# Five tiles of a modulation product moved from TensorE in a mixer to VectorE in a feed-forward

**Profiler page.** How to read it: one execution, slowest core, us unless ns; L and a number is a source line. 1 busy time by engine, 2 the same in 40 slices (tenths; PEclk the granted TensorE clock), 3 DMA queues, 4 the chain that set the end, 5 groups by cost and what they waited for, 6 DMA issues and landing times.

```text
span 1844.2 us, 28969 instructions
## 1 busy us (share of the span) xinstructions
PE 1787.6 (97%) x9894; PEld 1445.1 (78%) x9894; DVE 753.7 (41%) x1423; ACT 904.8 (49%) x1410; POOL 1377.4 (75%) x811
## 2 busy tenths in 40 slices
PE   9989999999899999999999999999999999999997
PEld 7667888766788888777888877778888977778886
DVE  4465423483555555453112455441114655441112
ACT  6356444544644454555434445554446445654443
POOL 7348999447988869568888884678887894578884
PEclk9999999999999999999999999999999999999999
DMA  7987656588977746345665553346654563346561
GB/s 268 256 266 227 193 188 226 174 276 268 302 249 245 249 135 189 120 129 184 206 189 193 157 175 115 114 150 197 201 189 154 161 194 116 114 149 193 183 192 69
DMA packets 255124, 348.26 MB, mean 189 GB/s; under 512 B 21176, under 2 KB 153400, under 8 KB 255032
## 3 DMA queue, kind: packets, MB, share of 16 engines
q1 hardware_dynamic: 252624, 341.49, 58.1%
q10 hardware_dynamic: 2408, 5.57, 1.1%
HBM read 343.24 MB, written 1.64 MB: 187 GB/s over the span
## 4 chain that ended last, share of the span: by engine, by line
PE 87%; DVE 5%; ACT 2%; DMA 2%; SPq 1%; issue 1%; POOL 1%; DVEq 0%; ACTq 0%; POOLq 0%
PE bank L2354 23%; PE bank L2356 23%; PE bank L2355 22%; PE bank L2462 2%; PE bank L3048 2%; PE bank L2398 1%; PE bank L2397 1%; PE bank L2396 1%; PE bank L3038 1%; PE bank L2428 1%; PE bank L3087 1%; SPq L725 1%; PE bank L2705 1%; DMA raw<-in_l_w_in 1%; ACT wh L834 1%
## 5 line engine op out<-in xcount | busy, mean ns | idle before, releaser
L807 POOL TENSOR_TENSOR wl<-raw,wh 128x1024 fp32r<-128x1024 f32 x300 | 734.3, 2459 | 109.6 <-ACT wh L999 84.6
L2354 PE MATMUL bank<-wh,xh 128*128 128x512 f32 (+2 forms) x1614 | 636.5, 394 | 13.2 <-POOL wl L767 6.9
L2356 PE MATMUL bank<-wl,xh 128*128 128x512 f32 (+2 forms) x1614 | 622.0, 385 | 0.0
L2355 PE MATMUL bank<-wh,xl 128*128 128x512 f32 (+2 forms) x1614 | 620.5, 384 | 0.0
L766 POOL TENSOR_TENSOR wl<-raw,wh 128x512 fp32r<-128x512 f32 (+1 forms) x232 | 309.9, 1336 | 298.0 <-ACT wh L834 297.8
L999 ACT ACTIVATE wh<-raw 128x1024 fp32r<-128x1024 f32 x270 | 286.6, 1062 | 434.3 <-PE bank L2356 417.7
L834 ACT ACTIVATE wh<-raw 128x1024 fp32r<-128x1024 f32 (+2 forms) x268 | 276.5, 1051 | 186.7 <-PE bank L2356 101.2
L2354 PEld LDWEIGHTS bank<-wh,xh 128*128 128x128 f32 x1614 | 304.1, 188 | 80.0 <-issue 15.8
L2356 PEld LDWEIGHTS bank<-wl,xh 128*128 128x128 f32 x1614 | 304.0, 188 | 62.1
L2355 PEld LDWEIGHTS bank<-wh,xl 128*128 128x128 f32 x1614 | 304.8, 189 | 56.1
L767 POOL TENSOR_TENSOR wl<-raw,wh 128x512 fp32r<-128x512 f32 (+1 forms) x232 | 309.0, 1332 | 0.0
(11 more groups left out here) (390 smaller groups left out, 1978.8 us busy)
## 6 DMA issues: line engine op xcount, KB each, us to landing
raw<-in_w_ffn_in SPq DMA_DIRECT2D x264, 256.0 KB, 2.9
raw<-in_w_in SPq DMA_DIRECT2D x224, 256.0 KB, 3.0
raw<-in_w_mod SPq DMA_DIRECT2D x152, 256.0 KB, 4.2
raw<-in_w_ffn_out SPq DMA_DIRECT2D x132, 256.0 KB, 2.9
raw<-in_l_w_gate SPq DMA_DIRECT2D x88, 256.0 KB, 3.6
raw<-in_l_w_up SPq DMA_DIRECT2D x88, 256.0 KB, 4.3
raw<-in_l_w_down SPq DMA_DIRECT2D x88, 256.0 KB, 3.4
raw<-in_l_w_in SPq DMA_DIRECT2D x48, 256.0 KB, 5.2
```

Of the source, the lines that this page charges most:

```text
L807: nc.gpsimd.tensor_tensor(wl[:, s, :], raw[:, s, :], words(wh)[:, s, :], ALU.subtract)\
L2354: mm(dst, x_hi, w_hi, start=first, stop=False, skip_group_check=True)
L2355: mm(dst, x_lo, w_hi, start=False, stop=False, skip_group_check=True)
L2356: return mm(dst, x_hi, w_lo, start=False, stop=last, skip_group_check=True)
```

**Old kernel.**

- time, median of 3: 1848.9 us (1844.4 to 1852.23)
- span of the profiled execution: 1844.2 us
- PE busy: 1787.6 us (97%)
- POOL busy: 1377.4 us (75%)
- ACT busy: 904.8 us (49%)
- DVE busy: 753.7 us (41%)
- chain that ended last: PE 87%, DVE 5%, ACT 2%, DMA 2%
- DMA: 348.26 MB, mean 189 GB/s

**Computes.**

```python
h = x
for i in range(DEPTH):                       # the first block: l0_*, l1_*
    h = layers[i](h)                         # mixer, then SwiGLU feed-forward
...
silu_c, silu_cc = jax.nn.silu(c), jax.nn.silu(c_ctx)
for l in range(DEPTH):                       # the second block: *_2
    mod = silu_c @ w_mod[l] + b_mod[l]
    mod_c = silu_cc @ w_mod[l] + b_mod[l]
    sh1, sc1, g1, sh2, sc2, g2 = jnp.split(mod[:, None, :], 6, axis=-1)
    csh1, csc1, cg1, csh2, csc2, cg2 = jnp.split(mod_c, 6)
    h = modulate(rms_norm(x, norm1[l]), sh1, sc1)
    ...
```

**Patch.**

`PE_MOD_TILES` goes from 7 to 2 for layer 0. The 20 chunks of the other five tiles leave the ring in the first mixer: those in the input projection, in the convolution and around it. Four stay ahead of the output projection (three before) and four ahead of the feed-forward's norm. The five tiles are made by DVE in `ffn0`, in turns with the state tables, from a buffer of their own, and added and turned by PE at its end. Tiles 7 to 11 stay in `ffn1`. In both feed-forwards the block of a step is loaded one step sooner: the first in `load_step(0, 0)`, the next in `load_step(0, 1)`, each behind waits for the accumulation (`mod_acc`); the load of `ctx` comes after those two steps.

```diff
@@ -23,8 +23,8 @@
 GU_W = 256
 FF_STEPS = FF // GU_W
 GU_CH = KD * 2 * GU_W // HALF
-PE_MOD_TILES = (7, 12)
-LATE_MOD = {"ffn1": 0}
+PE_MOD_TILES = (2, 12)
+LATE_MOD = {"ffn0": (0, 2), "ffn1": (0, 7)}
 MOD_BLOCKS = 10
 DN_CH = GU_W // P
 FF_CH = FF_STEPS * (GU_CH + DN_CH)
@@ -239,9 +239,8 @@
 
     plan = Plan()
     w_in2, w_mod = a["w_in_2"], a["w_mod_2"]
-    plan.gemm("in0", a["l0_w_in"], [512] * 5, at=[1536, 2048, 0, 512, 1024],
-              modulated={n: (0, w_mod[0]) for n in range(3, 5)})
-    for name, n in (("mod0_scores", 3), ("mod0_rows", 4), ("mod0_turned", 3), ("mod0_values", 3), ("mod0_outputs", 3)):
+    plan.gemm("in0", a["l0_w_in"], [512] * 5, at=[1536, 2048, 0, 512, 1024])
+    for name, n in (("mod0_scores", 0), ("mod0_rows", 0), ("mod0_outputs", 4)):
         plan.modulation(name, 0, w_mod[0], n)
     plan.gemm("out0", a["l0_w_out"], [512] * 2, halves=2)
     plan.modulation("mod0_norm", 0, w_mod[0], 4)
@@ -391,9 +390,12 @@
 
         used["ff1"] = KEEP + 2 * SSM_J * P
         sg1, h1 = view("ff1", TT, GU_W), view("ff1", TT, GU_W)
-        late_raw = {"ffn1": view("ff1", KD, SEQ, at=KEEP + 3456)}
+        late_raw = {"ffn0": view("ff0", KD, SEQ, at=KEEP), "ffn1": view("ff1", KD, SEQ, at=KEEP + 3456)}
         sums = view("ff1", MOD_BLOCKS, 2, SEQ)
-        late_sums = {"ffn1": [sums[:, d] for d in range(MOD_BLOCKS)]}
+        spare_sums = ([view("ff0", 512, at=ARENA - 512 * (i + 1)) for i in range(6)] +
+                      [extra[:, TT * D - 512 * (i + 1):TT * D - 512 * i] for i in range(3)] + [Y[:, 0, 0:512]])
+        late_sums = {"ffn0": [x.rearrange("p (s n) -> p s n", s=2) for x in spare_sums],
+                     "ffn1": [sums[:, d] for d in range(MOD_BLOCKS)]}
 
         used["l1"] = KEEP
         cz = [view("l1", SSM_J, P), view("l1", SSM_J, P)]
@@ -645,15 +647,13 @@
                 for c in range(GU_CH):
                     slot_free(j0 + c)
                     load_gu((j0 + c) % RING, gate, up, c, 0)
-                if between:
-                    between()
                 if j0 - 1 in plan.whole:
                     sp.wait_ge(chunk_used, j0)
 
                 def load_mod(part, col):
 
                     k = slice(part * KD // 2, (part + 1) * KD // 2)
-                    src = w_mod[LATE_MOD[name]][part * D // 2:(part + 1) * D // 2, bass.ds(col, SEQ)]
+                    src = w_mod[LATE_MOD[name][0]][part * D // 2:(part + 1) * D // 2, bass.ds(col, SEQ)]
                     sp.dma_start(late_raw[name][:, k, :], src.rearrange("(k p) n -> p k n", p=P)).then_inc(mod_loaded[part], 16)
 
                 def load_step(i, done, mod_load=lambda part: None):
@@ -668,21 +668,21 @@
                         if c in (2, 4):
                             mod_load(c // 2 - 1)
 
-                def next_mod(i):
+                def next_mod(i, done=0):
 
                     def mod_load(part):
-                        sp.wait_ge(mod_acc, i * 2 * KD + late_no[name] * MOD_BLOCKS * 2 * KD + KD * (part + 1))
-                        load_mod(part, i * SEQ + first_col + SEQ)
+                        sp.wait_ge(mod_acc, i * 2 * KD + (late_no[name] * MOD_BLOCKS + done) * 2 * KD + KD * (part + 1))
+                        load_mod(part, i * SEQ + first_col + (done + 1) * SEQ)
                     return mod_load
 
                 if name in LATE_MOD:
-                    first_col = 512 * PE_MOD_TILES[LATE_MOD[name]]
-                    load_step(0, 0)
-                    load_step(0, 1, lambda part: load_mod(part, first_col))
+                    first_col = 512 * LATE_MOD[name][1]
+                    load_step(0, 0, lambda part: load_mod(part, first_col))
+                    load_step(0, 1, next_mod(0))
+                    if between:
+                        between()
                     with sp.Fori(0, MOD_BLOCKS - 2) as i:
-                        load_step(i, 2, next_mod(i))
-                    for part in range(2):
-                        next_mod(MOD_BLOCKS - 2)(part)
+                        load_step(i, 2, next_mod(i, 1))
                 else:
                     with sp.Fori(0, FF_STEPS - 1) as i:
                         load_step(i, 0)
@@ -700,6 +700,7 @@
             for name in plan.order:
                 if name == "in1":
                     sp.wait_ge(res_done, TT)
+                    sp.wait_ge(mod_acc, 2 * KD * MOD_BLOCKS * (late_no["ffn0"] + 1))
                     for i, w in enumerate(("c_re", "c_im")):
                         sp.dma_start(cz[i], a[w].rearrange("p (j c) -> p j c", j=SSM_J)).then_inc(c_in, 16)
                 if name.startswith("ffn"):
...
@@ -1884,21 +1885,30 @@
 
             def rest_of_mod(name):
 
-                l, no = LATE_MOD[name], late_no[name]
+                (l, tile0), no = LATE_MOD[name], late_no[name]
                 dve.wait_ge(mod_added, no + 1)
                 v.tensor_copy(mod_rows, modbank[:, 0:SEQ]).then_inc(mod_row, 1)
-                dve.wait_ge(mod_tr, no + 3)
+                dve.wait_ge(mod_tr, 2 * no + 2)
                 bm = V_("b_mod").rearrange("p (l c n) -> p l c n", l=2, c=4)[:, l]
-                n = slice(PE_MOD_TILES[l], 12)
+                n = slice(tile0, tile0 + MOD_BLOCKS // 2)
                 for c in range(4):
                     src = modbank[:, 24 * c:24 * c + 24].rearrange("p (n s) -> p n s", s=2)
                     v.tensor_tensor(mod[:, l, c, n], src[:, n], spread(bm[:, c].unsqueeze(2), 12, 2)[:, n], ALU.add)\
                      .then_inc(mod_ready, 1)
-                dve.wait_ge(mod_ready, 4 * no + 12)
+                dve.wait_ge(mod_ready, 8 * no + 8)
 
             post_gemm("out0", "ffn0", "l0_ffn_pre")
             modulation(0)
-            ffn("ffn0", sg1, h1, state_tables())
+
+            def by_turns(*parts):
+
+                for _ in range(FF_STEPS - 1):
+                    for part in parts:
+                        next(part, None)
+                    yield
+
+            ffn("ffn0", sg1, h1, by_turns(mod_blocks("ffn0"), state_tables()))
+            rest_of_mod("ffn0")
 
 
             undivided_norm("mix1", "l1_mix_pre", accb)
...
@@ -2665,10 +2675,6 @@
                     if (i, part) == (0, 0):
                         x_ready("mix0", 2)
                         rows_turn("mix0", (2, 3))
-                    if i >= 3:
-                        if (i, part) == (3, 0):
-                            pe.wait_ge(c_set, 1)
-                        mod_chunk(j + 1)
                     if (i, part) == (2, 3):
                         pe.wait_ge(glu_done, 2)
                         u_turn(0)
@@ -2694,13 +2700,10 @@
                                  skip_group_check=True)
                 ins.then_inc(sc_done, 1)
 
-            def conv(c, first, last, mods=None):
-
-                j0, pieces = (plan.first[mods], plan.end(mods) - plan.first[mods]) if mods else (0, 0)
+            def conv(c, first, last):
+
                 b, e = divmod(c, 2)
                 for g in range(first, last):
-                    for j in range((g - first) * pieces // (last - first), (g + 1 - first) * pieces // (last - first)):
-                        mod_chunk(j0 + j)
                     for q in range(4):
                         ins = mm(conv_out[c][32 * q:32 * q + 32], tap_w[:, (4 * c + q) * TAP_GROUPS + g, :],
                                  shifted[4 * b + q][:, e, 4 * g:4 * g + SEQ], start=g == 0, stop=g == TAP_GROUPS - 1,
@@ -2710,7 +2713,7 @@
 
             pe.wait_ge(tap_set, CONV_T)
             pe.wait_ge(shift_in[0], 4 * 16)
-            conv(0, 0, TAP_GROUPS, "mod0_scores")
+            conv(0, 0, TAP_GROUPS)
             conv(1, 0, TAP_GROUPS)
             pe.wait_ge(shift_in[1], 8 * 16)
             pe.wait_ge(exp_done, 8)
@@ -2720,12 +2723,12 @@
                 ins = tr(bank[4][:, h * P:h * P + P], s0[:, 2 * h, :], ident)
             ins.then_inc(wt_tr, 1)
             pe.wait_ge(tap_out, 2)
-            conv(3, 0, 3, "mod0_rows")
+            conv(3, 0, 3)
             pe.wait_ge(w_done, 2)
             for i in range(2 * DHEADS):
                 ins = tr(bank[i // 4][:, (i % 4) * P:(i % 4) * P + P], s1[:, 2 * (i // 2), (i % 2) * P:(i % 2) * P + P], ident)
             ins.then_inc(wt_tr, 1)
-            conv(3, 3, 5, "mod0_turned")
+            conv(3, 3, 5)
             for qb in range(2):
                 pe.wait_ge(wt_ev, (1, 3)[qb])
                 for h in range(DHEADS):
@@ -2734,7 +2737,7 @@
                         ins = mm(bank[2 + qb][:, h * P:h * P + P], w, v0[:, kc, h * P:h * P + P], start=kc == 0,
                                  stop=kc == qb, skip_group_check=True)
                 ins.then_inc(pv_done, 1)
-            conv(3, 5, TAP_GROUPS, "mod0_values")
+            conv(3, 5, TAP_GROUPS)
             def normalised(at, src, done):
 
                 for c in range(CONV_T):
@@ -2747,6 +2750,7 @@
             pe.wait_ge(o_norm, 2)
             for b in range(2):
```

(19 more changed lines are left out.)

**Effect.** Change in run time: +1.1%.

The changed kernel takes 1869.7 us (median of 6 runs, 1862.1 to 1875.5) against 1849.2 us (6 runs, 1844.2 to 1852.2) for the kernel before: slower, by a ratio of 1.011 with a 95% interval of 1.0087 to 1.0133. The forecast was 8 us faster, so the sign is wrong.

What follows compares the result with a forecast made beforehand. The prediction took TensorE (PE) to set the pace around the change. Its terms, -8.7 - 4.8 - 1.5 + 3 + 3.3 + 0.5 = -8.2 us, gave 1840.7 us; it predicted 1840.5, between 1832 and 1850.

Steps and rivals of the forecast that it cites:

- The first mixer saves 12 us: First mixer, 20 modulation chunks removed: 8.7 us of matmuls, 4.8 of waits, 1.5 of clock saved, less 3 of new waits.
- the new waits: First mixer: without filler, PE waits sooner on softmax, attention norm and split of turned rows; 3 us lost, an estimate.
- The 4.8 us of chunk waits: First mixer: with ring slots free sooner, PE's waits go, 3.4 us at the output projection, 1.4 in the input projection.
- the clock: First mixer, behind the 3.4 us output-projection wait: matmuls ran at mean granted clock 0.96; 1.5 us gained, an estimate.
- Adding the blocks costs PE 3.3 us at the end of the first feed-forward: End of first feed-forward: PE gains 40 one-hot records, 2.3 us, and a second turn of rows, about 1 us.
- DVE's extra work costs 0.5 us in the first feed-forward: First feed-forward: ten DVE blocks, about 6.4 us each, mostly fit idle time; worst step about 1 us late, costing 0.5.
- The waits of the loading queue on the accumulation are hidden by the ring: Both feed-forwards: later waits of the loads on the accumulation looked hidden by the ring; no time was charged.
- The idle time of 5.6 to 8.8 us that was to take the block in: First feed-forward: VectorE idles 5.6 to 8.8 us before a product, 5.59 at 187.94, leaving room for the added block.
- The way named for a slower end: Both feed-forwards: weight queue stalls for VectorE, PE dry some 1 us in 20 steps, 1860 us; slower by over 0.5%: 0.10.

**Why the prediction was wrong.**

The main cause is the order of work on ACT, which the prediction did not look at. ACT rounds weights some chunks ahead of PE and does the first mixer's copies in between. Before the change the chunks behind the input projection were modulation chunks, which it skips. With most of them removed, the look-ahead reached the first chunk of the output projection, whose load comes only after transfers that wait for the mixer itself. ACT idled 20.7 us for it ahead of the last copies of queries and keys, and PE stood 16.7 us for the attention scores, at a mean granted clock of 0.66 from 76 to 106 us. With ACT's look-ahead ended before the output projection, and nothing else altered, the kernel took 1851.4 instead of 1869.7 us: 18.3 of the 20.5 us that were lost. The rest of the miss, the 8 us of gain that do not come even so, lies in terms that were too small, below.

Point by point:

- "The first mixer saves 12 us" (8.7 of matmuls, 4.8 of waits, 1.5 of clock, less 3 of new waits). This step failed, by its last term: the new waits were put at 3 us, and the one for the scores alone was 16.7 and 16.8 us in two traces. The mixer's end can be read at PE's first turn of rows for the first feed-forward: it came at 142.38 us before, at 157.33 and 148.92 in two traces of the changed kernel, and at 132.3 in the kernel with the look-ahead cut and the blocks loaded early in the first feed-forward only (the one that came out as fast as before). So 10 of the 12 us are there once the accident is undone. The 4.8 us of chunk waits did go, though not because the ring was free sooner: the four chunks left in it held up the queue for 41.0 us (22.7 with the look-ahead cut), behind which PE did not wait. In the same kernel the waits of PE from 60 to 130 us for ACT's copies and DVE's split rows came to 7.9 us against 2.2 before, so 5.7 more and not 3; the clock gave nothing (0.96 from 60 to 100 us against 1.00 before, 1.00 from 100 to 150 against 0.97). These parts do not add up exactly to the 10 us.
- The early loads themselves, a price that the prediction left at nothing. From that turn of rows to DVE's first product of the feed-forward it took 19.0 us before and in both kernels with late loads, and 21.6 to 22.7 us in all five traces with early ones: 2.6 to 3.7 us for block loads among the weights.
- "Adding the blocks costs PE 3.3 us at the end of the first feed-forward". Right in size: the stretch between the feed-forwards grew from 162.64 to 165.1 us in the changed kernel and to 166.15 us in the kernel as fast as before, by 2.5 and 3.5 us.
- "DVE's extra work costs 0.5 us in the first feed-forward". Too small: 4.5 to 5.6 us by two traces, 3.9 in the kernel as fast as before. The average load was read rightly, and the later steps hardly lengthen; the loss is one wait of some 5 us for the hidden rows of the second step. The idle time of 5.6 to 8.8 us that was to take the block in begins with the third product. Ahead of the second one DVE had none before the change, so a block of 6.4 us found no room there:

```profile
173.22 0.86 DVE L1559 SCALAR_TENSOR_TENSOR arena<-bank,small,arena 128x256 f32<-128x256 f32 x2
```

- "The waits of the loading queue on the accumulation are hidden by the ring". This failed as well, at one place: the second block's load waits for DVE to have used half of the first, the weights stand behind it for 9 us, and ACT, the silu and the hidden rows come late. In the second feed-forward, which had its blocks already, the early loads lengthened the stage from 163.3 to 166.5 and 167.1 us. Back on the old loads there alone (the look-ahead cut), the kernel went from 1851.4 to 1847.0 us.
- The way named for a slower end, a queue that stands still, was at work, but once in each feed-forward and not in each step: some 5 us each of waiting, not 20. That its 1860 us lies nearer to the 1869.7 measured is luck, since most of the loss has another cause.

Two of the causes were undone together: the look-ahead, and the early loads of the second feed-forward. The kernel then took 1846.95 us beside 1847.05 for the kernel before. The change without its two accidents is worth nothing: up to the first product of the first feed-forward it gives 6.3 us (10.0 by the mixer, less 3.7 by the early loads), the first feed-forward takes 3.9 (163.94 against 160.04), the stretch behind it 3.5, and the second feed-forward and the rest give 2.1 back: 1.0 us less in all, as the spans of the two traces (1843.2 and 1844.2 us) have it. What stays open is how much of the loss in the first feed-forward is the queue and how much is DVE held up by POOL: putting the second block's loads behind the weights removed the queue's part, and DVE's part grew in its place. A second buffer for the blocks was not tried, nor were the four kept chunks moved out of the ring's way.

**What to carry to other kernels.**

When pieces leave a shared ring, look at every engine that counts ahead in it, not only at the one that did the pieces: a look-ahead that used to end among skipped pieces may now end at one that cannot be loaded yet, and all the other duties that the engine has behind that chunk come late with it. A load that waits for its consumer holds up everything behind it in its queue, here weights for 9 us. Putting it behind the weights of the step is no sure cure: it shortened one feed-forward from 168.3 to 160.5 us, and in the other the wait on the hidden rows grew from 5.7 to 10.8 us. A long wait of PE for a short copy is read by asking what the copying engine waited for just before.

**What the runs showed of the hardware.**

In some executions a DVE operation with both inputs in SBUF was held up for as long as POOL's own operations followed each other without a pause. In the first trace of the changed kernel a reduction over 128x64 took 19.07 us, from 37.79 to 56.86, while POOL did operations of 1.3 us back to back, the last before its pause from 55.47 to 56.78; in the second trace the two reductions took 0.36 and 1.33 us. In the second trace, in turn, a multiplication took 27.49 us, and 0.81 us when repeated:

```profile
714.76 27.49 DVE L2122 TENSOR_TENSOR arena<-arena,small 128x640 f32<-128x640 f32 x1
...
744.41 0.81 DVE L2122 TENSOR_TENSOR arena<-arena,small 128x640 f32<-128x640 f32 x1
...
739.07 1.27 POOL L767 TENSOR_TENSOR wl<-raw,wh 128x512 fp32r<-128x512 f32 x1
740.29 1.27 POOL L768 TENSOR_TENSOR wl<-raw,wh 128x512 fp32r<-128x512 f32 x1
```

POOL's run ends at 741.56 and DVE's operation at 742.25. PE waited 9.0 us for what came after it, and the stretch behind the second feed-forward took 1209.3 us; it took 1196.1 to 1200.9 us in the five traces with no such long hold there, and 1209.8 to 1210.0 in the two others that had one. This comes in some executions and not in others of the same kernel. It goes with long times: with the second block's loads behind the weights the profiled execution, which had such a hold, took 1861.9 us, the longest of its ten, whose median is 1848.1. So it is likely a part of the spread from 1862.1 to 1875.5 us of the changed kernel, of whose six executions only one was profiled; that it is all of it was not shown. The Trainium skill, "SBUF — State Buffer", section "Who interferes with whom", says that a DVE instruction with two SBUF inputs contends with a GpSimd instruction that reads SBUF, and the page's section "Summary: rules for kernel authors" that the second one to issue fully blocks until the first finishes. The trace agrees with the contention as far as it shows: in the kernel with the second block's loads behind the weights POOL worked without a pause from 149.74 to 173.15 us; a table operation of DVE with both inputs in SBUF took 9.40 us in it, while twelve DVE operations with one of their two inputs in a bank took 4.79 us together from 159.35 us. It differs in that the hold lasted over a whole run of POOL instructions, 15 in the first case and some twenty in the second.
